# Turning the norm factors of x inside the last GLA key unit, and evicting the rank bank by bank

### What is the reference?

```python
h = rmsnorm(x, norm_pre_w[l])              # y = xf * rsqrt(mean(xf*xf) + EPS), times the weight
proj = h @ w_in[l]
dq, dk, dv, gq, gk, gv, g_lr, mq, gate = jnp.split(proj, IN_SPLIT_IDX, axis=-1)
log_alpha = jax.nn.log_sigmoid((g_lr @ w_gla_gate2[l] + b_gla_gate[l]).astype(jnp.float32)) / GLA_TAU
```

### What does the change do?

It moves `spread(1)` to the end of the first step of unit 42 and `spread(2)` to the end of its second (last) step. The rank's scaling is done bank by bank: `rank_scale(0)` in VectorE's turn for unit 41, `rank_scale(1)` in that for 42, each behind its half of `inv_b`. ScalarE's high copy is done bank by bank too (`rank_hi`). The copy of the low-weight rows stays on ScalarE, as two halves; the low part on VectorE becomes two halves, the first of which needs only the first high copy; the third copy (the second one of the high part) goes from ScalarE to VectorE, which reads it from `lr4` in SBUF instead of from PSUM. `take(0)` moves from the turn for unit 41 to that for 42 on both engines.

```diff
-X_SUM_AT, X_ROOT_AT, X_SPREAD_AT, X_COPY_AT, LR_OUT_AT = 40, 41, (43, 43), (42, 42), 42
+X_SUM_AT, X_ROOT_AT = 40, 41
+RANK_AT = (41, 42)
+X_SPREAD_STEPS = ((42, 0), (42, 1))
...
+            def rank_hi(b):
+
+                act.wait_ge(lr_scaled, b + 1)
+                act.activation(lr4[0:32, b * 512:(b + 1) * 512], ps[0:32, LR_BANK + b, :], ACT.Copy).then_inc(lr_hi, 1)
...
-                    act.wait_ge(lr_scaled, 1)
-                    t, q, b = lr4[:, :].rearrange("p (a c) -> p a c", a=2), 32, slice(LR_BANK, LR_BANK + 2)
-                    act.activation(t[0:q], ps[0:q, b, :], ACT.Copy)
-                    act.activation(t[q:2 * q], ps[q:2 * q, b, :], ACT.Copy)
-                    last = act.activation(t[3 * q:4 * q], ps[0:q, b, :], ACT.Copy)
+                    q = 32
+                    for b in range(2):
+                        last = act.activation(lr4[q:2 * q, b * 512:(b + 1) * 512], ps[q:2 * q, LR_BANK + b, :], ACT.Copy)
...
-                for n in range(2):
-                    if u == X_COPY_AT[n]:
-                        copy_spread(n + 1)
...
-                if u == LR_OUT_AT:
+                if u == RANK_AT[0]:
+                    copy_spread(1)
+                    rank_hi(0)
+                if u == RANK_AT[1]:
+                    take(0)
+                    copy_spread(2)
+                    rank_hi(1)
                     evac("lr")
-                if u == TAKE_AT:
-                    take(0)
...
+            def rank_scale(b):
+
+                dve.wait_ge(unit_used, END["lr"])
+                dve.wait_ge(n_copied, b + 2)
+                dve.tensor_tensor(ps[0:64, LR_BANK + b, :], ps[0:64, LR_BANK + b, :], inv_b[0:64, b * 512:(b + 1) * 512], ALU.mult).then_inc(lr_scaled, 1)
...
-                    dve.wait_ge(n_copied, 3)
-                    dve.tensor_tensor(ps[0:2 * q, b, :], ps[0:2 * q, b, :], inv_b[0:2 * q, :].rearrange("p (a c) -> p a c", a=2),
-                                      ALU.mult).then_inc(lr_scaled, 1)
+                    q = 32
+                    for b in range(2):
+                        dve.wait_ge(lr_hi, b + 1)
+                        t = lr4[:, b * 512:(b + 1) * 512]
+                        dve.tensor_tensor(t[2 * q:3 * q], ps[0:q, LR_BANK + b, :], r32(t[0:q]), ALU.subtract)
+                    last = dve.tensor_copy(lr4[3 * q:4 * q, :], r32(lr4[0:q, :]))
                     dve.wait_ge(evac_act, s)
-                    last = dve.tensor_tensor(t[2 * q:3 * q], ps[0:q, b, :], r32(t[0:q]), ALU.subtract)
...
-                if u == LR_OUT_AT:
+                if u == RANK_AT[0]:
+                    rank_scale(0)
+                if u == RANK_AT[1]:
+                    take(0)
+                    rank_scale(1)
                     evac("lr")
-                if u == TAKE_AT:
-                    take(0)
...
+                    if (u, n) in X_SPREAD_STEPS:
+                        spread(X_SPREAD_STEPS.index((u, n)) + 1)
...
-                for n in range(2):
-                    if u == X_SPREAD_AT[n]:
-                        spread(n + 1)
```

More of the change, by code:

```diff
@@ L216 @@
 MEM_SUM_AT, MEM_ROOT_AT, MEM_SPREAD_AT, MEM_COPY_AT, MEM_OUT_AT = 14, 14, 18, 18, 18
-X_SUM_AT, X_ROOT_AT, X_SPREAD_AT, X_COPY_AT, LR_OUT_AT = 40, 41, (43, 43), (42, 42), 42
+X_SUM_AT, X_ROOT_AT = 40, 41
+RANK_AT = (41, 42)
+X_SPREAD_STEPS = ((42, 0), (42, 1))
 SUM_BANK, SPREAD_BANK, X_BANK = 6, 7, 5
 SPLIT_GATE_AT, SMALL_LOADS_AT, KEEP_INV_AT = 33, 30, FIRST["m2"]
-BIASES_AT, STORE_AT, TAKE_AT = 0, 11, 41
+BIASES_AT, STORE_AT = 0, 11
 MK_BANK, MV_BANK, LR_BANK = 4, 5, 6
@@ L450, in build @@
         fed_hi, fed_lo, sq_added, folded, kept = sems("fed_hi", "fed_lo", "sq_added", "folded", "kept")
-        n_sums, n_var, n_root, n_inv, n_spread, n_copied, ma_scaled, lr_scaled, k_scaled = sems(
-            "n_sums", "n_var", "n_root", "n_inv", "n_spread", "n_copied", "ma_scaled", "lr_scaled", "k_scaled")
+        n_sums, n_var, n_root, n_inv, n_spread, n_copied, ma_scaled, lr_scaled, lr_hi, k_scaled = sems(
+            "n_sums", "n_var", "n_root", "n_inv", "n_spread", "n_copied", "ma_scaled", "lr_scaled", "lr_hi", "k_scaled")
         gk_act, gk_dve, ident2_made = sems("gk_act", "gk_dve", "ident2_made")
```

### What does the profiler show before the change?

One profiled execution on the slowest core, in us unless ns is written; L12 is line 12 of the kernel. 1 busy time (PEld: TensorE's weight loads), 2 busy tenths in 40 slices (PEclk: granted clock), 3 DMA queues, 4 the chain that ended last, 5 costly groups with the idle time before them and its releaser, 6 DMA issues.

```text
span 667.9 us, 10411 instructions; the slowest of 8 cores (662.8 to 667.9 us)
## 1 busy us (share of the span) xinstructions
PE 627.2 (94%) x3806; PEld 560.2 (84%) x3806; DVE 317.7 (48%) x588; ACT 350.8 (53%) x658; POOL 330.9 (50%) x276
## 2 busy tenths in 40 slices
PE   5999999699998999999999999999999999999793
PEld 3889888588887888888899999999989989889572
DVE  4897974586757312312222131332234344343896
ACT  5866661756545434444435474564564453543674
POOL 2001211124433645465546575656687676675682
PEclk9999999799999999999999999999999999999998
DMA  8977684067247547877544454544757443467692
GB/s 243 320 213 174 164 215 125 10 154 158 86 144 165 168 137 176 207 168 192 164 152 140 144 189 143 188 137 148 216 166 175 133 126 101 146 144 204 189 264 79
DMA packets 64422, 109.64 MB, mean 164 GB/s; under 512 B 12231, under 2 KB 17671, under 8 KB 64372
## 3 DMA queue, kind: packets, MB, share of 16 engines
q1 hardware_dynamic: 61920, 103.05, 56.0%
q0 software_dynamic: 1616, 4.69, 2.3%
q10 hardware_dynamic: 836, 1.24, 0.8%
HBM read 107.86 MB, written 6.99 MB: 172 GB/s over the span
## 4 chain that ended last, share of the span: by engine, by line
PE 78%; DVE 9%; ACT 4%; DMA 3%; issue 2%; POOL 2%; SPq 1%; DVEq 0%; ACTq 0%
PE ps L1483 27%; PE ps L1464 5%; PE ps L1462 5%; PE ps L1463 5%; PE ps L1408 4%; PE ps L1407 4%; PE ps L1406 4%; PE ps L1432 4%; PE ps L1433 4%; PE ps L1434 4%; DVE w_lo L1008 2%; POOL w_lo L650 1%; DMA over_mem<-in_mem_t 1%; DMA w_raw<-in_w_units 1%; PE ps L1622 1%
## 5 line engine op out<-in xcount | busy, mean ns | idle before, releaser
L650 POOL TENSOR_TENSOR w_lo<-w_raw,w_hi 128x512 fp32r<-128x512 f32 x205 | 269.4, 1334 | 225.9 <-ACT w_hi L726 225.3
L726 ACT ACTIVATE w_hi<-w_raw 128x512 fp32r<-128x512 f32 (+1 forms) x293 | 176.6, 624 | 158.6 <-PE ps L1464 39.2
L1008 DVE TENSOR_TENSOR w_lo<-w_raw,w_hi 128x512 fp32r<-128x512 f32 x101 | 84.7, 852 | 95.3 <-ACT w_hi L726 89.5
L1483 PE MATMUL ps<-hTa_hi,w_hi 128*128 128x352 f32 (+1 forms) x352 | 92.6, 344 | 8.0 <-POOL w_lo L650 6.5
L1483 PE MATMUL ps<-hTa_lo,w_hi 128*128 128x352 f32 (+1 forms) x352 | 88.6, 333 | 0.0
L1462 PE MATMUL ps<-w_hi,hTa_hi 128*128 128x256 f32 x288 | 81.1, 281 | 0.0
L1464 PE MATMUL ps<-w_hi,hTa_lo 128*128 128x256 f32 x288 | 81.0, 281 | 0.0
L1463 PE MATMUL ps<-w_lo,hTa_hi 128*128 128x256 f32 x288 | 80.9, 281 | 0.0
L1483 PE MATMUL ps<-hTa_hi,w_lo 128*128 128x352 f32 (+1 forms) x320 | 80.4, 332 | 0.0
L1483 PEld LDWEIGHTS ps<-hTa_hi,w_hi 128*128 128x128 f32 x352 | 57.8, 192 | 13.0 <-issue 8.2
L1483 PEld LDWEIGHTS ps<-hTa_lo,w_hi 128*128 128x128 f32 x352 | 58.7, 190 | 0.0
(11 more groups left out here) (254 smaller groups left out, 1177.2 us busy)
## 6 DMA issues: line engine op xcount, KB each, us to landing
w_raw<-in_w_units SPq DMA_DIRECT2D x274, 256.0 KB, 4.0
w_raw<-in_x_units SPq DMA_DIRECT2D x32, 256.0 KB, 5.2
over_h<-in_x_t SPq DMA_DIRECT2D x16, 384.0 KB, 5.6
bias_tables<-bias_rows SPq DMA_DIRECT2D x12, 320.0 KB, 6.9
over_v<-in_w_units SPq DMA_DIRECT2D x14, 256.0 KB, 4.9
tab<-bias_tables POOLq DMA_DIRECT2D x12, 256.0 KB, 3.7
over_b<-in_x_t SPq DMA_DIRECT2D x16, 128.0 KB, 7.3
bias_tables<-bias_rows SPq DMA_DIRECT2D x12, 160.0 KB, 5.9
```

Of the source, the lines that this page charges most:

```text
L650: pool.tensor_tensor(low(u), raw(u), r32(w_hi[:, u % PARTS, :]), ALU.subtract).then_inc(lo_pool, 1)
L726: act.activation(dst, src, ACT.Copy).then_inc(hi_done, 1)
L1008: dve.tensor_tensor(low(u), raw(u), r32(w_hi[:, u % PARTS, :]), ALU.subtract).then_inc(lo_dve, 1)
L1483: mm = pe.matmul(out_, wt, (thi, tlo)[part], start=first and n == 0 and opens, stop=final and n == len(passes) - 1 and closes)
```

### How long did it take before?

| | |
|---|---|
| time, median of 3 runs (lowest to highest) | 673.32 us (672.82 to 673.54) |
| the profiled execution: its own time, its span | 669.67 us, 667.9 us |
| spans of the 8 cores in it | 662.8 to 667.9 us |
| PE busy, share of the span | 627.2 us, 94% |
| ACT, POOL, DVE busy | 350.8, 330.9, 317.7 us |
| mean granted TensorE clock, core 6 (the slowest) | 0.990 |
| share of the chain that ended last: PE, DVE, ACT | 78%, 9%, 4% |

### What was expected?

TensorE's 5.1 us wait before `z` and the half clock behind it bound the kernel; on core 1, 4.10 and 1.62 us give 6.4 off the slowest, less 0.2 is 6.2: 673.3 to 667.1 us, range 665.7 to 669.9.

### Faster or slower?

The edit saved 0.91% of the run time.

The changed kernel took 668.69 us (median of 4 runs, 667.12 to 669.21), the kernel before 673.43 us (672.82 to 674.62). The measured ratio is 0.9909, with a 95% interval of 0.9886 to 0.9932. It is not the quotient of these two medians, which differ by 4.7 us (0.9930); that lies inside the interval, and what parts the two figures is not shown. The forecast was 667.1 of 673.3, 0.9908.

The account below looks back on a forecast made before the run.

Parts of the forecast that it names:

- the range: Whole kernel: median between 665.7 and 669.9 us, meant to hold 8 in 10.
- the sum: Whole kernel: added-up step times, 6.2 us off, a profiled span of 661.7 us and a median of 667.1.
- The transposes: TensorE, unit 42: sets start at 111.27 and 114.46, their 0.78 us gap goes, TensorE is done 1.01 us earlier.
- The chain to `z`: Copy, scaling, high copy, subtractions and third copy up to `z` of head 0: 4.10 us gained (3.73 to 4.52).
- the memset's pace: VectorE's third copy, SBUF to SBUF: priced from memset rows, 0.213 us per further 256 columns, 0.91 for 1024.
- rival A: TensorE behind the gap before `z`: clock still falls on at least one slowest core, 668.7 us; chance 0.27.
- The 1.83 us row: Core 6, earlier profile: a TensorE gap of 1.83 us left the clock at 1.00, cited for the clock being kept.
- The clock's gain: TensorE from `z` of head 0 to head 1: full clock gives back 2.57 us on core 6, 1.62 on core 1.
- What is late next: Behind `z`: abs only 3.6 us earlier, second `z` just fits, first score has nothing to spare; 0.2 us counted.
- B: Behind `z` of head 0: TensorE waits again if min or keys are late, gain 3.6 us, 669.7; chance 0.10.
- D: First score: the wait moves there for late keys and the clock falls, slower at about 675.4 us; chance 0.04.
- Rival C: Rank eviction: VectorE and ScalarE slow each other on banks 6 and 7, `z` 1.2 us later, 670.4; chance 0.09.

Follow-up runs that it names:

- e5: Against the changed kernel, VectorE's third copy reads the rank from PSUM instead of SBUF: 665.40 us, ratio 0.9934 to the kernel before.
- e4: Against the changed kernel, the third copy runs on ScalarE behind the low-weight rows instead of on VectorE: 665.10 us, ratio 0.9927 to the kernel before.
- e6: Against the changed kernel, `z` of head 0 stands one step later, behind unit 44's second step: 663.75 us, ratio 0.9903 to the kernel before.
- e9: The changed kernel measured again without edit, beside the kernel before on one chip: 663.12 us against 670.66, ratio 0.9902.
- e1: The changed kernel measured again without edit, beside the kernel before on one chip: 664.07 us against 670.66, ratio 0.9906.
- e2: Against the changed kernel, only the transposes are moved, the rank scaled and evicted as before: 669.16 us, ratio 0.9980 to the kernel before.

### Why was the prediction right, and where it was off?

- **The ratio.** Forecast 0.9908, measured 0.9909, 0.9906 and 0.9902. The forecast time was 667.1, the median 668.69: inside the range, 1.6 us over. The two cores with the 0.81 clock are the likely reason, since the other six ended at 662.7 us or earlier; that is argued, not shown. That forecast and ratio agree to a few ten-thousandths is luck: the interval is 0.0023 to either side, and the sum was short by half a microsecond. At the first score the changed kernel is 6.0 us earlier on core 1 and 7.0 on core 6, where the sum had 5.5 and 6.5.
- **The transposes.** As said: second set 3.25 us behind the first (3.19), no gap between them, `z` 7.5 us behind the first set (7.9 was forecast). One reading was off and did no harm: the operation that ends at 110.19 is not the last on the factors. One more follows (line 1049, 110.22 to 110.39), still 0.9 us ahead of the transposes.
- **The chain to `z`.** 4.50 us, where the sum had 4.10 and the upper bound 4.52. Three terms were too large. The third copy took 0.69 us instead of 0.91: the memset's pace was the wrong neighbour. The estimate from the Trainium skill, "VectorE: DVE Perf Modes", section "The perf-mode tier table (the rule you actually need)", was some 0.69, by an fp32 copy within SBUF running at twice the rate of a two-tensor operation; the trace agrees with 0.69. With the source in PSUM (e5) the same copy took 1.22. The subtractions take 1.30 us back to back (116.58 to 117.88): the second high copy is through at 117.17, before the first subtraction is (117.23), so it holds nothing up; in the sum it did. That makes 0.15 us from the start of the scaling on. The last 0.1 us: the scaling starts 1.39 us behind the second transposes and not 1.50, because ScalarE starts the factor copy 0.5 us behind the start of `take(0)` and not 0.6. Together 0.47 us, less the 0.06 by which the second transposes come later than forecast.
- **The gap and rival A.** The sum had a gap of 2.0 us and took the clock as kept on the slowest cores, with 0.27 for the other case. The gap was 1.57, where no core fell. e5 shows what would have been at 2.1: half of the cores fall, 1.5 us each. The choice was right here by luck, because the gap was mis-sized to the safe side; for a gap of 2.0 it would have been a poor one, since the slowest of eight decides. The 1.83 us row that spoke for it was one core's: in the changed kernel's own profile a core fell behind 1.87 us (last section).
- **The clock's gain.** `z` to `z` 4.77 us against 4.69 in the sum; gains of 1.45 to 2.8 us by core, 2.5 on core 6 (2.57 in the sum) and 1.5 on core 1 (1.62).
- **What is late next.** Nothing: no wait at the second `z` and none at the first score, where I had put 0.2 us. Rivals B and D did not come. But min of head 0 is close behind. On core 3 it ends at 123.35, 0.15 us ahead of the second `z`, and e4 and e6 make TensorE wait for it:

```profile
122.06 1.29 DVE L1184 TENSOR_SCALAR e<-ps,bgh 128x1024 f32<-128x1024 f32 x1 [0.79 <-ACT e L846]
```

- **Rival C.** The two engines did not slow each other: beside the first subtraction (0.65 us) ScalarE's high copy takes 0.59 from the same banks, as much as the first high copy, which ran alone (113.28, 0.59), and the second subtraction beside the low-weight copy takes 0.65 too.

### What carries over to other kernels?

When TensorE waits at the end of a chain that other engines pass to and fro, look for the half of it that can run beside TensorE's earlier work, and for the last steps that one engine can do without a handoff. Count what the gap costs behind its end too: here 4.5 us came from the start of `z` and another 1.5 to 2.8 us, by core, from the clock. And when a gap is gone, ask which wait stood just behind it: moving `z` alone gave nothing, with the table load out of ScalarE's path it gave 0.8 us at the first score.

### What did the runs show of the hardware?

- Whether TensorE's clock falls behind a gap of a given length is not the same on all cores of one execution: at the changed place none of 24 fell at 1.57 us, four of eight at 2.10, four at 2.27, three at 2.45, all at 4.48 and 5.1. Behind the gaps of 2.1 to 2.45 us a core that fell took 1.1 to 1.6 us more over the next 4.8 to 5.1 us of work, behind those of 4.48 and 5.1 us 1.5 to 2.8 us more.
- These figures give no safe length. In the first profile of the changed kernel core 3 fell to half clock behind a gap of 1.87 us, and core 5 kept the full clock behind one of the same length (each gap, then a stretch of 2 us soon behind it). In that of e9, core 1 fell behind 1.75 us.

```profile
28.11 0.39 PE L1455 MATMUL ps<-memT_hi,w_hi 128*128 128x256 f32 x1 [1.87 <-DVE w_lo L1014]
30.00:32.00 2.00, 2.00 (x11) 2.00 (x11) 2.00 (x4) 2.00 (x5) 0.80 (x1) 0.50 1.01 288
...
17.96 0.59 PE L1498 MATMUL ps<-hTa_hi,w_hi 128*128 128x512 f32 x2 [1.87 <-DVE hTb_lo L1031]
20.00:22.00 2.00, 2.00 (x14) 1.78 (x13) 2.00 (x4) 1.31 (x4) 0.00 (x0) 1.00 1.06 386
```

- A third level of the granted clock, 0.81, can lie over some cores of a die and not over the others. These are cores 5 and 7 of one die in the first profile of the changed kernel (columns as in the stretches above):

```profile
86.00:88.00 2.00, 2.00 (x15) 1.81 (x14) 2.00 (x3) 0.00 (x0) 0.00 (x0) 1.00 1.01 340
...
86.00:88.00 2.00, 2.00 (x13) 1.87 (x12) 1.89 (x3) 0.07 (x1) 0.00 (x0) 0.81 1.03 365
```

Core 6 has 0.81 in these 2 us too, core 4 has 1.00 from 84 to 92. The Trainium skill, "TensorE: Matmul & The Clock Gate", section "Seeing it yourself", tells of a current limit that takes a whole die to 13/16 (0.8125) of the clock when three or more cores run dense matmuls. The level agrees; in this profile it lay over two cores of the die and not over the other two; from 36 to 44 us it lay over cores 0 and 1 of the other die and not over cores 2 and 3, and in the profiles of e1 and e9, the same kernel, over none.
- Splitting a copy of 32 rows costs ScalarE little: 0.59 us for 32 x 512 and 1.07 for two in a row, where one of 32 x 1024 took 1.01 (e2).
